# The expert gain g2 moved to VectorE's PSUM read-out, and residual sums of four tail tiles taken in PSUM

**Trace summary.** One profiled execution on the slowest core, in us unless ns is written; L12 is line 12 of the kernel. 1 busy time (PEld: TensorE's weight loads), 2 busy tenths in 40 slices (PEclk: granted clock), 3 DMA queues, 4 the chain that ended last, 5 costly groups with the idle time before them and its releaser, 6 DMA issues.

```text
span 1162.8 us, 13890 instructions
## 1 busy us (share of the span) xinstructions
PE 1076.6 (93%) x4896; PEld 854.5 (73%) x4896; DVE 895.8 (77%) x861; ACT 668.4 (57%) x603; POOL 256.2 (22%) x213
## 2 busy tenths in 40 slices
PE   5899898798999699967999999999999999999976
PEld 2476575486888588866888888888888888888762
DVE  2674777878979634567789898898898988988828
ACT  5535687661112211233787787777877877778713
POOL 0030132123321100001242332323323323233100
PEclk8999898899999899957999999999999999999988
DMA  9521112122755532269899999999999999999276
GB/s 335 185 73 48 37 37 74 37 72 73 225 173 202 196 109 109 92 256 395 335 375 387 371 372 378 375 387 383 367 398 378 374 388 375 390 386 379 106 284 247
DMA packets 73868, 295.38 MB, mean 254 GB/s; under 512 B 12678, under 2 KB 47590, under 8 KB 61543
## 3 DMA queue, kind: packets, MB, share of 16 engines
q1 hardware_dynamic: 64328, 278.10, 63.4%
q0 software_dynamic: 9504, 16.80, 3.8%
HBM read 283.33 MB, written 29.36 MB: 269 GB/s over the span
## 4 chain that ended last, share of the span: by engine, by line
PE 78%; DVE 10%; ACT 4%; DMA 3%; issue 2%; SPq 1%; POOL 1%; POOLq 0%; DVEq 0%; ACTq 0%
PE main L743 12%; PE main L744 12%; PE main L745 12%; PE lat L743 11%; PE lat L745 10%; PE lat L744 10%; PE main L992 2%; PE lat L854 2%; PE b L1022 1%; PE b L899 1%; DMA x_all<-in_x 1%; DVE fin_y L1989 1%; DVE fin_x L2004 1%; DMA fin_y<-y_d 1%; DVE fin_y L2002 1%
## 5 line engine op out<-in xcount | busy, mean ns | idle before, releaser
L1677 DVE TENSOR_TENSOR w_lo<-raw,w_hi 128x2048 fp32r<-128x2048 f32 x192 | 428.8, 2288 | 56.0 <-ACT w_hi L1257 56.0
L1257 ACT ACTIVATE w_hi<-raw 128x2048 fp32r<-128x2048 f32 x192 | 356.9, 1912 | 12.2 <-PE lat L745 6.6
L743 PE MATMUL lat<-w_hi,xT_hi 128*128 128x512 f32 x512 | 207.3, 405 | 5.2 <-DVE xT_lo L1898 5.2
L745 PE MATMUL lat<-w_hi,xT_lo 128*128 128x512 f32 x512 | 201.3, 393 | 0.0
L744 PE MATMUL lat<-w_lo,xT_hi 128*128 128x512 f32 x512 | 201.0, 392 | 0.0
L743 PE MATMUL main<-h_hi,ws_hi 128*128 128x512 f32 x320 | 129.7, 405 | 4.5 <-POOL ws_lo L618 4.3
L745 PE MATMUL main<-h_hi,ws_lo 128*128 128x512 f32 x320 | 125.5, 392 | 0.0
L744 PE MATMUL main<-h_lo,ws_hi 128*128 128x512 f32 x320 | 125.5, 392 | 0.0
L743 PEld LDWEIGHTS lat<-w_hi,xT_hi 128*128 128x128 f32 x512 | 97.4, 190 | 32.4 <-DVE w_lo L1677 7.7
L745 PEld LDWEIGHTS lat<-w_hi,xT_lo 128*128 128x128 f32 x512 | 96.8, 189 | 21.2
L744 PEld LDWEIGHTS lat<-w_lo,xT_hi 128*128 128x128 f32 x512 | 97.2, 190 | 18.3
(11 more groups left out here) (294 smaller groups left out, 1691.6 us busy)
## 6 DMA issues: line engine op xcount, KB each, us to landing
raw<-in_exp_w_gate SPq DMA_DIRECT2D x32, 2048.0 KB, 10.4
raw<-in_exp_w_up SPq DMA_DIRECT2D x32, 2048.0 KB, 11.5
raw<-in_exp_w_down SPq DMA_DIRECT2D x32, 2048.0 KB, 11.0
piece<-in_ada_w SPq DMA_DIRECT2D x24, 1024.0 KB, 5.4
piece<-in_w_in SPq DMA_DIRECT2D x10, 1024.0 KB, 5.9
fin_y<-y_d SPq DMA_DIRECT2D x8, 1024.0 KB, 13.3
x_all<-in_x SPq DMA_DIRECT2D x2, 2048.0 KB, 9.8
piece<-in_w_out SPq DMA_DIRECT2D x4, 1024.0 KB, 5.8
```

Of the source, the lines that this page charges most:

```text
L743: pe.matmul(out_ap, a[0], b[0], start=first, stop=False)
L745: return pe.matmul(out_ap, a[1], b[0], start=False, stop=last)
L1257: act.activation(w_hi[k][:], raw[c.slot][:, UNIT * hf:UNIT * hf + UNIT], ACT.Copy).then_inc(S["hi_done"], 1)
L1677: dve.tensor_tensor(w_lo[k][:], raw[c.slot][:, UNIT * hf:UNIT * hf + UNIT], w_hi[k][:], ALU.subtract)\
```

**Old kernel.**

| what | value |
|---|---|
| median of 3 runs | 1164.13 us (1162.66 to 1166.19) |
| the profiled execution's own time | 1164.6 us |
| its span | 1162.8 us |
| TensorE busy | 1076.6 us (93%) |
| VectorE busy | 895.8 us (77%) |
| ScalarE busy | 668.4 us (57%) |
| GpSimd busy | 256.2 us (22%) |
| chain that ended last | PE 78%, DVE 10%, ACT 4%, DMA 3% |
| DMA over the span | mean 254 GB/s |

**Reference program.**

```python
# hier_moe: each token goes to two experts of one group; gates are (T, 2)
def run_block(args):
    xblk, e = args
    return (jax.nn.silu(xblk @ w_gate[e]) * (xblk @ w_up[e])) @ w_down[e]
...
y = jnp.einsum('tkd,tk->td', y_assign.reshape(t_n, TOP_K, d), gates)
# block, last layer
x = x + g2 * hier_moe(m_l, *moe_args).reshape(x.shape)   # g2: one value per channel
# reference
return rmsnorm(x, final_norm_g)    # x * rsqrt(mean(x*x) + eps) * g
```

**Patch.** Three things change. First, the read-out of a block's result moves from ScalarE to VectorE and multiplies by the token's gate and by g2 in one instruction. On VectorE it stands between `h_low` of one block and the low parts of the next down weights. Second, the tail no longer multiplies by g2. For tiles 2, 3, 5 and 6 TensorE accumulates x, y0 and y1 in PSUM, x ahead of the loads of y, and ScalarE and VectorE read the sum there; tiles 0, 1, 4 and 7 are added in two steps on VectorE. Third, the 40 small matmuls that TensorE ran ahead of the tail are gone.

```diff
-WARM = 40
+ALONE = (0, 1, 4, 7)
...
-        b6 = ctx.enter_context(nc.psum_tensor("b6", [P, 512], F32))
-        b7 = ctx.enter_context(nc.psum_tensor("b7", [P, 512], F32))
-        fin_sum = (main[:, 0, :], main[:, 1, :], lat[:].rearrange("p a n -> p (a n)"))
+        b67 = ctx.enter_context(nc.psum_tensor("b67", [P, 2, 512], F32))
+        b6, b7 = b67[:, 0, :], b67[:, 1, :]
+        fin_sum = {2: main[:, 0, :], 3: main[:, 1, :], 5: lat[:].rearrange("p a n -> p (a n)"),
+                   6: b67[:].rearrange("p a n -> p (a n)")}
...
-            for n in range(WARM):
-                pe.matmul(b7[:, 0:P], ones[:], ident[:], start=True, stop=True)
-            pe.wait_ge(S["moe_done_a"], 1)
-            for t in range(1, NT):
+            pe.wait_ge(S["moe_done_v"], 1)
+            for t in fin_sum:
+                pe.wait_ge(S[f"fx{t // 4}"], 16)
+                for h in range(2):
+                    pe.matmul(fin_sum[t][:, 512 * h:512 * h + 512], ident[:], fin_x[t // 4][:, t % 4, 512 * h:512 * h + 512],
+                              start=True, stop=False)
+            for t in fin_sum:
                 pe.wait_ge(fin_in[t], 16)
-                if t >= 4:
-                    pe.wait_ge(S["fmul"], t - 2)
                 for h in range(2):
                     for k in range(TOPK):
-                        mm = pe.matmul(fin_sum[t % 3][:, 512 * h:512 * h + 512], ident[:], fin_y[t][:, k, 512 * h:512 * h + 512],
-                                       start=(k == 0), stop=(k == TOPK - 1))
+                        mm = pe.matmul(fin_sum[t][:, 512 * h:512 * h + 512], ident[:], fin_y[t][:, k, 512 * h:512 * h + 512],
+                                       start=False, stop=(k == TOPK - 1))
                 mm.then_inc(S["fadd"], 1)
...
# ScalarE
-                act.activation(y_e[b.par][:], main[:, 1, :], ACT.Copy, scale=gate_now[b.par][:]).then_inc(S["y_out"], 1)
...
             for t in range(NT):
-                act.wait_ge(S["fsum"], t + 1)
-                act.activation(fin_y[t][:, 1, :], fin_x[t // 4][:, t % 4, :], ACT.Square, accum_out=ssq[:, t:t + 1]).then_inc(S["fsq"], 1)
+                if t in ALONE:
+                    act.wait_ge(S["fsum"], ALONE.index(t) + 1)
+                    h = fin_x[t // 4][:, t % 4, :]
+                else:
+                    act.wait_ge(S["fadd"], list(fin_sum).index(t) + 1)
+                    h = fin_sum[t]
+                act.activation(fin_y[t][:, 1, :], h, ACT.Square, accum_out=ssq[:, t:t + 1]).then_inc(S["fsq"], 1)
...
# VectorE
+                dve.scalar_tensor_tensor(out=y_e[b.par][:], in0=main[:, 1, :], scalar=gate_now[b.par][:], in1=fin_rows[:, 0, :],
+                                         op0=ALU.mult, op1=ALU.mult).then_inc(S["y_out"], 1)
...
                     h_low(before(b))
+                    if n >= 2:
+                        y_out(before(before(b)), cs[0].n - 1)
                     lo(cs[2], 0)
                     lo(cs[2], 1)
...
+            dve.memset(marks[:, 3:4], 0.0).then_inc(S["moe_done_v"], 1)
             dve.wait_ge(S["fx0"], 16)
             dve.wait_ge(S["fx1"], 16)
+
+            def total(t):
+                y, x = fin_y[t][:, 0, :], fin_x[t // 4][:, t % 4, :]
+                dve.wait_ge(fin_in[t], 16)
+                tt(y, y, fin_y[t][:, 1, :], ALU.add)
+                own.wait()
+                dve.tensor_tensor(x, x, y, ALU.add).then_inc(S["fsum"], 1)
...
-            for t in range(NT):
-                y, x = fin_y[t][:, 0, :], fin_x[t // 4][:, t % 4, :]
-                if t == 0:
...
-                dve.tensor_tensor(y, both, fin_rows[:, 0, :], ALU.mult).then_inc(S["fmul"], 1)
-                dve.wait_ge(S["fmul"], t + 1)
-                dve.tensor_tensor(x, x, y, ALU.add).then_inc(S["fsum"], 1)
-                if t:
-                    norm(t - 1)
-            norm(NT - 1)
+            total(0)
+            total(1)
+            norm(0)
+            norm(1)
+            norm(2)
+            total(4)
+            norm(3)
+            norm(4)
+            norm(5)
+            total(7)
+            norm(6)
+            norm(7)
```

More of the change, by code:

```diff
@@ L329, in layer @@
             y_out unit_used hi_done lo_done
-            fx0 fx1 frow_in fadd fmul fsum fsq fstd fout out_done moe_done_a moe_done_p""".split()
+            fx0 fx1 frow_in fadd fsum moe_done_v fsq fstd fout out_done moe_done_a moe_done_p""".split()
         S = {n: sem(n) for n in names}
@@ L1319, in step @@
                     hi(cs[1], 0)
-                if n >= 2:
-                    y_out(before(before(b)), cs[0].n - 1)
                 if n >= 1:
@@ L1355, in _ @@
             h_high(b, cs[2].n)
-            y_out(before(b), cs[2].n)
-            y_out(b, LAST.n)
             more = act.value_load(n_ovf[0:1, 0:1], min_val=0, max_val=NOVF)
@@ L1370, in _ @@
                         hi(cs[2], 1)
-                        y_out(b, cs[2].n)
                 act.nop()
@@ L1906, in h_mul, with y_out @@
                 dve.tensor_tensor(h_act[:], lat[:, 1, :], s_act[:], ALU.mult).then_inc(S["h_set"], 1)
+            def y_out(b, c_down):
+                dve.wait_ge(S["unit_used"], 2 * c_down + 2)
+                dve.wait_ge(S["ex_gate"], b.n + 1)
+                if not (isinstance(b.n, int) and b.n < 2):
+                    dve.wait_ge(scat[b.par], 16 * b.half)
+                dve.scalar_tensor_tensor(out=y_e[b.par][:], in0=main[:, 1, :], scalar=gate_now[b.par][:], in1=fin_rows[:, 0, :],
+                                         op0=ALU.mult, op1=ALU.mult).then_inc(S["y_out"], 1)
             def h_low(b):
@@ L1938, in _ @@
             step(*plain(1))
+            dve.wait_ge(S["frow_in"], 32)
             step(*plain(2))
@@ L1947, in _ @@
             h_low(b)
+            y_out(before(b), cs[2].n)
+            y_out(b, LAST.n)
             more = dve.value_load(n_ovf[0:1, 0:1], min_val=0, max_val=NOVF)
@@ L1978, in _ @@
                         lo(cs[2], 1)
+                        y_out(b, cs[2].n)
                 dve.nop()
-            dve.wait_ge(S["frow_in"], 32)
+            dve.memset(marks[:, 3:4], 0.0).then_inc(S["moe_done_v"], 1)
             dve.wait_ge(S["fx0"], 16)
             dve.wait_ge(S["fx1"], 16)
+            def total(t):
[4 more added lines that the diff above has]
+                dve.tensor_tensor(x, x, y, ALU.add).then_inc(S["fsum"], 1)
             def norm(t):
@@ L1988, in norm @@
                 own.wait()
-                dve.scalar_tensor_tensor(out=fin_y[t][:, 0, :], in0=fin_x[t // 4][:, t % 4, :], scalar=rstd[:, t:t + 1],
-                                         in1=fin_rows[:, 1, :], op0=ALU.mult, op1=ALU.mult).then_inc(S["fout"], 1)
-            for t in range(NT):
-                y, x = fin_y[t][:, 0, :], fin_x[t // 4][:, t % 4, :]
-                if t == 0:
[L1995 to L2001, removed]
-                dve.tensor_tensor(y, both, fin_rows[:, 0, :], ALU.mult).then_inc(S["fmul"], 1)
-                dve.wait_ge(S["fmul"], t + 1)
-                dve.tensor_tensor(x, x, y, ALU.add).then_inc(S["fsum"], 1)
-                if t:
-                    norm(t - 1)
-            norm(NT - 1)
+                if t in ALONE:
+                    dve.wait_ge(S["fsum"], ALONE.index(t) + 1)
+                    h = fin_x[t // 4][:, t % 4, :]
+                else:
+                    h = fin_sum[t]
+                dve.scalar_tensor_tensor(out=fin_y[t][:, 0, :], in0=h, scalar=rstd[:, t:t + 1],
+                                         in1=fin_rows[:, 1, :], op0=ALU.mult, op1=ALU.mult).then_inc(S["fout"], 1)
+            total(0)
[10 more added lines that the diff above has]
+            norm(7)
 _INS = ["x", "c", "ctx", "c_ctx", "ada_w", "ada_b", "norm1_g", "norm2_g", "w_in", "rnn_conv_w", "rnn_conv_b", "rg_wa",
```

**Effect.** The kernel now needs 0.79% less time.

| what | before | changed |
|---|---|---|
| median | 1164.13 us (5 runs, 1161.24 to 1166.21) | 1154.35 us (5 runs, 1153.92 to 1156.66) |
| profiled execution: its own time, span | 1164.6 us, 1162.8 us | 1153.92 us, 1152.0 us |
| VectorE busy | 895.8 us | 920.9 us |
| ScalarE busy | 668.4 us | 635.8 us |

The ratio is 0.9921, with a 95% interval of 0.9899 to 0.9942. VectorE does 25 us more than before and the kernel is 9.8 us shorter.

The account below looks back on a forecast made before the run. TensorE was taken to bound the expert loop and VectorE the tail, with its last store 8.5 us earlier at about 1154. The sum was 1164.1 - 8.5 + 0.5 = 1156.1 us, predicted as 1156, range 1151.5 to 1161.5.

Parts of the forecast that it names:

- The place: Whole kernel: TensorE sets the pace in the expert loop, VectorE in the tail, where its stretch took 35.7 us before.
- VectorE's work in the tail: Tail: four tiles with two additions of 1.22 us and eight norms, 21.4 us, plus waits; last norm ends at about 1151.
- the slow first sum on TensorE: Tail: without the small matmuls TensorE may be slower at tile 2, delaying norms 2 and 3 by some 3 us.
- The bound of the queues: Tail: 8.4 MB of loads and 4.2 MB of stores at about 410 GB/s take 30.7 us, to about 1152.
- VectorE's path: Tail: stepping through the new order, last norm at about 1151, last store at about 1154, 8.5 us earlier than before.
- The loop: Expert loop: read-out of about 1.28 us goes into VectorE's wait behind hT_lo; 0 to +2 us expected.
- The wait of VectorE for ScalarE: Expert loop: 28.6 us ahead of the low parts, 6.7 us ahead of hT_lo; the larger takes the read-out.
- The last read-out: Last block: the read-out stands ahead of the last scatter and adds 0.2 us.
- The way to the other side: Loop: read-out pushes w_lo back 0.4 us at each of 30 experts, costing 12 us, time 1167.6 us; slower 0.06.

**Why the prediction was right, and where its terms were off.**

The main cause of the 9.8 us is that the tail's work was taken off VectorE and off TensorE together, so that the queues are full until the last norm. Before, VectorE had 17 additions and multiplications of 1.22 us and eight norms from the first tile of y on, with one wait of 3.7 us, and its stretch of 35.7 us set the end; the change leaves eight and eight and a stretch of 24.8 us. The parts don't add up one by one. With g2 taken out of the tail alone the kernel took 1164.3 us beside 1164.7, since TensorE's sums came 3.43 us apart and VectorE waited for each. With only the tiles divided between the two engines, and g2 still in the tail, it took 1167.2 us, of which some 1.7 us are a lower clock of TensorE. With both, but x still added by VectorE, it took 1159.6 us, and with x accumulated in PSUM as well, as in the change, 1154.4 us. Leaving out the 40 small matmuls was not run by itself.

Point by point:

- The place. That VectorE sets the pace of the tail, TensorE that of the loop, held. From the first load of y to the end the changed kernel took 10.4 us less in the traces, and the loop and the last block together 0.8 us more.
- VectorE's work in the tail was put at 21.4 us and its last norm at 1151, 26.9 us after the first addition. These 26.9 us came out as 24.8, with 3.1 us of waits. The term that was too large is the slow first sum on TensorE, put at some 3 us of delay for the third and fourth norm. The small matmuls are gone, but the matmuls of x took their place: the granted clock was 0.52 from 1119 to 1123 us, while they began, and 1.00 from 1124 to 1143, and the sums of y ran at full clock from 1128.8. In the run without the matmuls of x the clock was at 0.50 from 1119 to 1128 us, the first sum began at half clock, the third norm came 2.2 us later, and VectorE's stretch was 26.2 us, near the forecast; the kernel took 1154.7 us all the same, so the clock matters for the stretch and hardly for the time. The Trainium skill, "TensorE: Matmul & The Clock Gate", section "What's actually happening", says that the low clock of 1.2 GHz is TensorE's state when idle and that activity releases it; the traces agree, with 0.50 late in the 17 idle us of that run, and 1.00 from 1124 us on, behind the first matmuls of x, in the changed kernel.
- The bound of the queues, 12.6 MB at about 410 GB/s from 1121 to 1152 us, was right to a microsecond: 410 GB/s from 1124 to 1150 us, and the span ended at 1152.0. The forecast took VectorE's path instead, which it had at 1154 and so as the later of the two; that path turned out shorter, and the queues' bound is what was met. With half of the width of eight additions left out, 4.1 us less work on VectorE, the kernel took 1155.0 us, no less than with them. So VectorE's work no longer ends the tail. The queues do, by their bytes or by when they land the tiles of y; which of the two wasn't separated, and TensorE's sums of tiles 5 and 6, some 3.5 us each, stand behind such a landing.
- The loop, put at 0 to 2 us, took 0.2 us more in the trace of the changed kernel and up to 1.0 us more in four others with the read-out on VectorE. The wait of VectorE for ScalarE took the read-out in, as forecast (28.6 us of it in 300 before, 9.6 after). The pace of the loop is 17.9 us per expert; the forecast had 17.6, from counting 17 in a window that holds 16.7.
- The last read-out, put at 0.2 us, is the step that failed in its mechanism. The forecast saw only that the operation takes 1.28 us in place of 1.11. But on VectorE the read-out of the block before stands in line behind `hT_lo`, the low part of what the last product multiplies, while ScalarE did it beside it; TensorE idles 0.9 us longer and then runs eight matmuls at half clock (granted 0.50 from 1106 to 1109 us), and the last read-out starts 2.5 us later. Only 0.6 us of it reach the loads of y, since the last scatter's landing comes 2.1 us sooner after its issue. In four other traces with the read-out on VectorE loop and last block together lost 0.9 to 2.2 us. With the read-out put back on ScalarE (and g2 left out) the kernel took 1155.0 us, no less, which is not explained. Why the scatter lands sooner is only argued: 2 MB of x were on the queues in front of it, issued at 1108.6, and landed at about 1117.8, so that a scatter issued later has less to wait for.
- The way to the other side, a loop that pays 0.4 us per expert, didn't come about: TensorE waited 4.7 us for `w_lo` between 700 and 1000 us in both kernels.

The errors were small and partly made up for each other. In the profiled executions the stretch from the first load of y to the end was put 1.9 us too long and the last block 0.4 us too short, and 1.2 us of the spans' difference lie where both kernels run the same code, which is luck. The median lies 1.8 us under the forecast of 1156.1.

**What to carry to other kernels.**

Where two engines pass tiles to each other, write down what each needs per tile before one is relieved: here VectorE needed 3.8 us and TensorE 3.4, so 1.2 us per tile taken off VectorE could bring 0.4 at most, and the tiles had to be divided anew to have the rest. Add up the bytes of the stage too, since they tell where the gain ends. An operation that fits a wait in the steady loop can still stand in the way at the last turn, where there is no next block to hide behind.

**What the runs showed of the hardware.**

- A short pause and a loss of clock came together. In the three traces with the read-out on ScalarE TensorE idled 1.74 us ahead of the last down product, and all its matmuls ran at full clock. In the five with the read-out on VectorE it idled 2.65 us, and each time seven or eight matmuls, beginning 0.6 to 1.4 us into the product, followed each other every 0.43 us in place of every 0.23, at a granted clock of 0.50. With only the tiles divided between the engines, 2.33 idle us ahead of the first sum of y were followed by a granted clock of 0.53 from 1131 to 1134 us.
- The queues held 410 GB/s of loads and stores together for 26 us, with one core at work. The Trainium skill, "DMA: Bandwidth & Descriptors", section "Where 436 GB/s comes from", gives 435 GB/s as the ceiling of the fabric; the trace agrees, with 410 GB/s at a DMA share of 1.02. The same section says that between HBM and SBUF a limit of about 358 GB/s per core binds; the 410 GB/s measured here lie above it, and the measurement decides.
- The added multiplication by g2 is nearly free where it rides on the read-out: VectorE takes 1.275 us for gate and g2 together, ScalarE took 1.106 for the gate alone, and a separate multiplication took 1.22.
